# A decoder layer's tail: residual products in two parts, an earlier last turn, gate weights split ahead of the second norm, reordered low parts

### What does this kernel compute?

```python
    # end of _token_mix: o_att and o are the attention's and the recurrence's outputs
    y_hgrn = o.astype(h.dtype) @ w_pb
    g_att, g_hgrn = jnp.split(jax.nn.sigmoid(gates), N_BRANCH, axis=-1)
    return (g_att * y_att + g_hgrn * y_hgrn) @ w_o
...
def _swiglu(x, w_in, w_out):
    a, u = jnp.split(x @ w_in, 2, axis=-1)
    return (jax.nn.silu(a) * u) @ w_out
...
        h = _layer_norm(ALPHA * h + mix, ln2_g[i], ln2_b[i])
        h = _layer_norm(ALPHA * h + 0.5 * _swiglu(h, ffn2_w_in[i], ffn2_w_out[i]), ln3_g[i], ln3_b[i])
        h = h + jax.nn.sigmoid(h @ ple_w_gate[i]) * (p[i] @ ple_w_proj[i])
```

### Which lines change?

Four things change, all in the tail. (a) The residual products for norm 1, sixteen of 128 x 128, stood together behind both turns of `m`. Now the half for bank 0 stands ahead of the first `hgrn` unit, behind a wait until bank 0 is free, and the half for bank 1 between the two turns of `m`; GpSimd makes the scaled identities earlier for that. (b) The last gated rows are turned behind the first of the two `out` units of the step before, not behind the second. (c) Before, three gate units were split by ScalarE ahead of norm 2 (two of them by VectorE, the third inside the norm). Now ScalarE splits five ahead of it: one behind the last `in` unit, one behind the last gated rows' making, two behind their turn, one just before the norm; VectorE splits the first four ahead of the norm and the fifth inside. (d) In both norms the first pair is turned around: VectorE makes `y` from the bank first, ScalarE copies `T_hi` from it, and VectorE's splits inside a norm stand between the pairs (norm 1: behind the first `y`, the second and the third low part; norm 2: behind the second low part) and no longer ahead of all pairs.

```diff
--- before.py
+++ after.py
@@ -2207,10 +2207,12 @@
 
         setup, loaded, lb_ready, lb_expd = Step(sem("setup")), sem("loaded"), sem("lb_ready"), sem("lb_expd")
         main_done, main_free = sem("main_done"), sem("main_free")
+        K.hgrn_main_free = main_free
         q_sig_made, q_made, f_made, scanned, k_made = sem("q_sig_made"), sem("q_made"), sem("f_made"), sem("scanned"), sem("k_made")
         turn_done, turn_free = sem("turn_done"), [sem(f"turn_free{b}") for b in range(2)]
         level_done, chain = sem("level_done"), sem("chain")
         state_done, state_ready, out_done = sem("state_done"), sem("state_ready"), sem("out_done")
+        K.hgrn_states = state_done
         hg_sig, hg_made, squared, rms_done, inv_done = sem("hg_sig"), sem("hg_made"), sem("squared"), sem("rms_done"), sem("inv_done")
         pool_ready, normed = sem("pool_ready"), sem("normed")
         block = K.block
@@ -2656,6 +2658,7 @@
     ATT, HG_TURN, HGRN, MERGED, MIX, EMBED = attention_banks(), (5, 6), (7, 4), (5, 7), (0, 1), (2, 3)
     NORMED, IN, TURN, OUT, GATE = ((4, 5, 6, 7), (4, 5, 0, 1)), (0, 1), (2, 3), (6, 7), (2, 3)
     FINAL = OUT
+    BANK_0_USE = max(use for use, bank in enumerate(HGRN_BANKS) if bank == MIX[0])
     with ExitStack() as ctx:
         def sb(n, shape, dt=F32):
             return ctx.enter_context(nc.sbuf_tensor(f"tail_{n}", shape, dt))
@@ -2749,7 +2752,7 @@
                     yield "turn", s - 1
                 if kind == "in" and x == KT // 2 - 1:
                     yield "gate", s
-                if what == ("out", FFN_STEPS - 2, 1):
+                if what == ("out", FFN_STEPS - 2, 0):
                     yield "turn", FFN_STEPS - 1
 
 
@@ -2757,6 +2760,8 @@
         NORM_SPLITS = AT["in", 0, 1]
         FIRST_SPLITS = AT["in", 0, 0] + SPLIT_SLOTS - 1
         LATE_SPLITS = AT["gate", 0]
+        GATE_SPLITS = {("unit", AT["in", FFN_STEPS - 1, KT // 2 - 1]): 1, ("gate", FFN_STEPS - 1): 1, ("turn", FFN_STEPS - 1): 2}
+        READY_SPLITS = LATE_SPLITS + sum(GATE_SPLITS.values())
 
         def mixer_splits():
 
@@ -2770,10 +2775,13 @@
                     behind = 2
                 elif what == "unit" and AT["in", 0, KT // 2 - 1] < x < AT["out", FFN_STEPS - 2, 0]:
                     behind = min(LATE_SPLITS - split, x + SPLIT_SLOTS - split, 2 if x >= AT["in", 2, 2] and x % 2 else 1)
+                if (what, x) in GATE_SPLITS:
+                    assert split + behind >= LATE_SPLITS
+                    behind += GATE_SPLITS[what, x]
                 for _ in range(behind):
                     yield "split", split
                     split += 1
-            assert split == LATE_SPLITS
+            assert split == READY_SPLITS
 
         @block.scalar
         def _(act):
@@ -2792,6 +2800,10 @@
                 for x in (2, 3):
                     act.activation(xn[:, quarter(x)], ps[banks[1]][:, quarter(x - 2)], ACT.Identity, bias=shift[:, :], scale=rstd[:, :]).then_inc(xn_ready[1], 1)
                 for x in range(4):
+                    if x == 0:
+                        act.wait_ge(y_ready, 4 * n + 1)
+                        act.activation(T_hi[:, pair(0), :], y[:, pair(0), :], ACT.Copy).then_inc(T_high, 1)
+                        continue
                     act.wait_ge(xn_turned, 4 * n + x + 1)
                     for k in (2 * x, 2 * x + 1):
                         ins = act.activation(T_hi[:, k, :], ps[NORMED[n][x]][:, k % 2 * P:(k % 2 + 1) * P], ACT.Identity,
@@ -2841,12 +2853,11 @@
                         used(act, ("out", x - 2, 1))
                     act.activation(gT_hi[:, x % 2, :, :], ps[TURN[x % 2]][:, 0:FFN_COLS].rearrange("p (f q) -> p f q", f=2), ACT.Copy)\
                        .then_inc(gT_high, 1)
-            for u in range(LATE_SPLITS, LATE_SPLITS + 3):
-                split(u)
+            split(READY_SPLITS)
 
             act.activation(scratch[:, :], eps[:, 0:1], ACT.Sqrt)
             norm(1, OUT)
-            for u in range(LATE_SPLITS + 3, TAIL_UNITS):
+            for u in range(READY_SPLITS + 1, TAIL_UNITS):
                 split(u)
 
             act.activation(scratch[:, :], eps[:, 0:1], ACT.Sigmoid)
@@ -2856,10 +2867,11 @@
 
         @block.gpsimd
         def _(pool):
+            pool.wait_ge(K.hgrn_states, HEADS)
+            for n, scale in enumerate((ALPHA, 2 * ALPHA)):
+                pool.tensor_scalar(eye[:, n, :], ident[:, :], scale, None, ALU.mult).then_inc(eye_ready, 1)
             pool.wait_ge(pT_high, 1)
             pool.tensor_tensor(pT_lo[:, :, :], pT[:, :, :], pT_hi[:, :, :].bitcast(F32), ALU.subtract).then_inc(pT_ready, 1)
-            for n, scale in enumerate((ALPHA, 2 * ALPHA)):
-                pool.tensor_scalar(eye[:, n, :], ident[:, :], scale, None, ALU.mult).then_inc(eye_ready, 1)
 
         @block.vector
         def _(dve):
@@ -2867,7 +2879,7 @@
                 if u < TAIL_UNITS:
                     tail_split_lo(dve, K, u, w_hi[u % SPLIT_SLOTS], w_lo[u % SPLIT_SLOTS])
 
-            def norm(n, banks, meanwhile):
+            def norm(n, banks, between):
 
 
                 for h in range(2):
@@ -2882,17 +2894,23 @@
                        .then_inc(xn_ready[0], 1)
                     if x == 0:
                         dve.scalar_tensor_tensor(shift[:, :], mean_var[:, 0:1], -1.0, rstd[:, :], ALU.mult, ALU.mult).then_inc(scale_ready, 1)
-                for u in meanwhile:
-                    split(u)
                 for x in range(4):
-                    dve.wait_ge(T_high, T_parts(n) + x + 1)
+                    if x:
+                        dve.wait_ge(T_high, T_parts(n) + x + 1)
+                    else:
+                        dve.wait_ge(xn_turned, 4 * n + 1)
                     for k in (2 * x, 2 * x + 1):
                         ins = dve.tensor_scalar(y[:, k, :], ps[NORMED[n][x]][:, k % 2 * P:(k % 2 + 1) * P], cols[:, n + 1, 0, k:k + 1],
                                                 cols[:, n + 1, 1, k:k + 1], ALU.mult, ALU.add)
                     ins.then_inc(y_ready, 1)
+                    if ("y", x) in between:
+                        split(between["y", x])
+                    dve.wait_ge(T_high, T_parts(n) + x + 1)
                     dve.wait_ge(y_ready, 4 * n + x + 1)
                     dve.tensor_tensor(T_lo[:, pair(x), :], y[:, pair(x), :], T_hi[:, pair(x), :].bitcast(F32),
                                       ALU.subtract).then_inc(T_ready, 1)
+                    if ("low", x) in between:
+                        split(between["low", x])
 
             dve.memset(eps[:, 0:1], LN_EPS)
             dve.memset(eps[:, 1:2], 4 * LN_EPS).then_inc(eps_ready, 1)
@@ -2923,8 +2941,8 @@
                     split(MERGE_SPLITS)
             for u in range(MERGE_SPLITS + 1, NORM_SPLITS):
                 split(u)
-            norm(0, MIX, [NORM_SPLITS, NORM_SPLITS + 1])
-            for u in range(NORM_SPLITS + 2, FIRST_SPLITS):
+            norm(0, MIX, {("y", 0): NORM_SPLITS, ("low", 1): NORM_SPLITS + 1, ("low", 2): NORM_SPLITS + 2})
+            for u in range(NORM_SPLITS + 3, FIRST_SPLITS):
                 split(u)
             for what, x in mixer_splits():
                 if what == "split":
@@ -2939,10 +2957,8 @@
                     dve.wait_ge(gT_high, x + 1)
                     dve.tensor_tensor(gT_lo[:, x % 2, :, :], ps[TURN[x % 2]][:, 0:FFN_COLS].rearrange("p (f q) -> p f q", f=2),
                                       gT_hi[:, x % 2, :, :].bitcast(F32), ALU.subtract).then_inc(gT_ready, 1)
-            for u in range(LATE_SPLITS, LATE_SPLITS + 2):
-                split(u)
-            norm(1, OUT, [LATE_SPLITS + 2])
-            for u in range(LATE_SPLITS + 3, TAIL_UNITS):
+            norm(1, OUT, {("low", 1): READY_SPLITS})
+            for u in range(READY_SPLITS + 1, TAIL_UNITS):
                 split(u)
             dve.wait_ge(final_turned, 1)
             for h in range(2):
@@ -2995,10 +3011,10 @@
                     ins = pe.transpose(ps[bank][:, n * P:(n + 1) * P], src[:, (first + n) * P:(first + n + 1) * P], ident[:, :])
                 ins.then_inc(done, 1)
 
-            def residual(n, own, banks):
+            def residual(n, own, banks, tiles=range(KT)):
 
                 pe.wait_ge(eye_ready, n + 1)
-                for k in range(KT):
+                for k in tiles:
                     pe.matmul(ps[banks[k // 4]][:, k % 4 * P:(k % 4 + 1) * P], own(k), eye[:, n, :], start=k % 4 == 0, stop=False)
 
             def turn_norm(n):
@@ -3013,6 +3029,9 @@
             def embed_unit(k):
                 by_unit("embed", lambda k: (pT_hi[:, k, :], pT_lo[:, k, :]), EMBED, [k], PLE_TILES, None, 1)
 
+            own_rows = lambda k: K.own_h[:, k * OWN:(k + 1) * OWN]
+            pe.wait_ge(K.hgrn_main_free, BANK_0_USE + 1)
+            residual(0, own_rows, MIX, range(4))
             by_unit("hgrn", rows_of, HGRN, range(KT - 2), KT, 0, 1)
             by_half("hgrn", HGRN, KT - 2, 0, 1)
             pe.wait_ge(pT_ready, 1)
```

(2 more changed lines are left out.)

### What did one profiled run look like?

How to read it: one execution, slowest core, us unless ns; L and a number is a source line. 1 busy time by engine, 2 the same in 40 slices (tenths; PEclk the granted TensorE clock), 3 DMA queues, 4 the chain that set the end, 5 groups by cost and what they waited for, 6 DMA issues and landing times.

```text
span 1317.4 us, 17535 instructions; the slowest of 8 cores (1313.9 to 1317.4 us)
## 1 busy us (share of the span) xinstructions
PE 1297.3 (98%) x6475; PEld 1077.5 (82%) x6475; DVE 766.7 (58%) x1082; ACT 573.4 (44%) x907; POOL 381.7 (29%) x277
## 2 busy tenths in 40 slices
PE   9999999999999999999989999999999999999997
PEld 7878888888888878888868897988888888877885
DVE  5965455454545588877783333325553442289986
ACT  5523333333333344446684323224432121387875
POOL 0656565566554103040134422232132000010000
PEclk9999999999999999999999999999999999999999
DMA  7243333333244899745653123214411012399993
GB/s 226 66 147 124 128 137 102 114 119 130 90 134 139 203 266 325 238 133 166 198 189 124 64 65 113 81 33 128 156 49 38 27 57 88 129 297 324 339 325 118
DMA packets 78148, 195.27 MB, mean 148 GB/s; under 512 B 9456, under 2 KB 13936, under 8 KB 78064
## 3 DMA queue, kind: packets, MB, share of 16 engines
q1 hardware_dynamic: 76624, 189.44, 45.1%
q10 hardware_dynamic: 1440, 4.72, 1.2%
HBM read 167.65 MB, written 26.48 MB: 147 GB/s over the span
## 4 chain that ended last, share of the span: by engine, by line
PE 85%; DVE 6%; DMA 3%; ACT 2%; POOL 1%; issue 1%; SPq 1%; DVEq 0%; ACTq 0%; POOLq 0%
PE bank L1572 23%; PE bank L165 16%; PE bank L167 16%; PE bank L166 16%; PE bank L2962 2%; PE bank L2966 2%; PE bank L2963 2%; DMA ffn_x<-in_xT 1%; DVE hT_lo L2638 1%; PE bank L2566 1%; PE bank L2553 1%; DMA ffn_out_raw<-s_rows 1%; DVE w_lo L2638 1%; DMA w_raw<-in_units 1%; PE bank L2527 1%
## 5 line engine op out<-in xcount | busy, mean ns | idle before, releaser
L148 DVE TENSOR_TENSOR w_lo<-w_raw,w_hi 128x1024 fp32r<-128x1024 f32 (+1 forms) x106 | 121.5, 1153 | 139.3 <-ACT w_hi L1510 117.5
L165 PE MATMUL bank<-w_hi,hT_hi 128*128 128x512 f32 x436 | 172.0, 395 | 2.1 <-DVE hT_lo L1184 2.0
L167 PE MATMUL bank<-w_hi,hT_lo 128*128 128x512 f32 x436 | 170.0, 390 | 0.0
L166 PE MATMUL bank<-w_lo,hT_hi 128*128 128x512 f32 x436 | 169.7, 389 | 0.0
L1572 PE MATMUL bank<-hT_hi,w_hi 128*128 128x512 f32 (+2 forms) x448 | 160.3, 358 | 0.0
L1572 PE MATMUL bank<-hT_lo,w_hi 128*128 128x512 f32 (+2 forms) x448 | 158.2, 353 | 0.0
L1572 PE MATMUL bank<-hT_hi,w_lo 128*128 128x512 f32 (+2 forms) x448 | 157.4, 351 | 0.0
L165 PEld LDWEIGHTS bank<-w_hi,hT_hi 128*128 128x128 f32 x436 | 81.9, 188 | 20.3 <-DVE w_lo L148 2.4
L1572 PEld LDWEIGHTS bank<-hT_hi,w_hi 128*128 128x128 f32 x448 | 84.4, 188 | 15.0 <-issue 4.7
L167 PEld LDWEIGHTS bank<-w_hi,hT_lo 128*128 128x128 f32 x436 | 81.8, 188 | 17.2
L166 PEld LDWEIGHTS bank<-w_lo,hT_hi 128*128 128x128 f32 x436 | 81.9, 188 | 16.4
(11 more groups left out here) (415 smaller groups left out, 2968.9 us busy)
## 6 DMA issues: line engine op xcount, KB each, us to landing
w_raw<-in_units SPq DMA_DIRECT2D x138, 512.0 KB, 5.0
acc<-in_units SPq DMA_DIRECT2D x36, 512.0 KB, 18.1
more_raw<-in_units SPq DMA_DIRECT2D x36, 512.0 KB, 18.1
g_rows<-ffn_tiles SPq DMA_DIRECT2D x43, 256.0 KB, 3.8
w_raw<-in_units SPq DMA_DIRECT2D x34, 256.0 KB, 8.3
s_rows<-ffn_s_tile SPq DMA_DIRECT2D x29, 256.0 KB, 2.0
w_raw<-s_rows SPq DMA_DIRECT2D x24, 256.0 KB, 4.0
w_raw<-g_rows SPq DMA_DIRECT2D x22, 256.0 KB, 6.2
```

Source lines behind the costliest of these rows:

```text
L148: dve.tensor_tensor(self.lo[:, ring_slot(u), 0:width], tile, self.hi[:, ring_slot(u), 0:width].bitcast(F32), ALU.subtract).then_inc(self.r ...
L165: pe.matmul(out, s_hi, m_hi, start=start and x == 0, stop=False, skip_group_check=onto)
L166: pe.matmul(out, s_hi, m_lo, start=False, stop=False, skip_group_check=onto)
L167: last = pe.matmul(out, s_lo, m_hi, start=False, stop=stop and x == n - 1, skip_group_check=onto)
```

### What were the times without the change?

| | |
|---|---|
| time, median of 3 runs (lowest to highest) | 1321.18 us (1321.17 to 1321.25) |
| profiled execution, its own time | 1319.24 us |
| its span, slowest core (all: 1313.9 to 1317.4) | 1317.4 us |
| TensorE busy | 1297.3 us (98%) |
| VectorE busy | 766.7 us (58%) |
| ScalarE busy | 573.4 us (44%) |
| chain that ended last, TensorE's share | 85% |
| the same, VectorE's share | 6% |
| granted clock, all cores | 0.999 to 1.0 |

### What was predicted before the run?

TensorE, busy 98% of the span, was taken as the bound, so only its waits could be won. 0.95 us up to norm 2 plus 1.4 us in the gate units gave 2.35 us, near 1318.8 us, range 1318.1 to 1320.2.

### Faster or slower?

New time over old: 0.9978, so close to no change.

| | before | after |
|---|---|---|
| time, median of 13 runs each | 1320.81 us | 1317.47 us |
| ratio, with its 95% interval | | 0.9978 (0.9969 to 0.9986) |
| profiled execution, its own time | 1319.24 us | 1317.35 us |
| its span, slowest core (all) | 1317.4 us (1313.9 to 1317.4) | 1315.5 us (1310.8 to 1315.5) |
| tail of a core, mean of the profile's eight | 152.23 us | 149.37 us |

The change made the kernel faster by 0.22%, about 2.9 us. The interval stands for 1.8 to 4.1 us: that the kernel became faster is shown, but whether by more than 0.2% (2.64 us) is not. In some executions the cores of one die show a lower granted clock and the time is up to 160 us longer (1480.26 us before, 1417.15 and 1402.83 us after); the ratios and all that is said of scatter and of stretches leave these out, the medians count them.

A forecast was written before the change was run, and what follows sets the result against it.

The forecast's parts named there:

- what comes ahead of the gate units: Tail up to norm 2: its start some 0.95 us earlier, norm 1's 0.3 us included, as VectorE's statistics begin sooner.
- The term for the gate units: Gate units after norm 2: both TensorE waits go, 0.65 us and 0.75 us with the restarts, 1.4 us in all.
- TensorE can only win where it waits for another engine: Whole tail: TensorE runs nearly without gaps, so only its few waits for VectorE or ScalarE can be won.
- The residual products win 0 to 0.1 us: Before the second mix unit: VectorE's splits set its start, so products filling two waits of 1.8 us win 0 to 0.1.
- Norm 1 wins 0.3 us: Norm 1: TensorE waits of 0.59 and 0.47 us become a shorter one for the last low part, 0.3 us.
- The last out step starts earlier: End of the out steps: rows turned a unit sooner let the last step start 0.8 us earlier.
- The gate split ahead of the turned rows: Before the last out step: a gate split of 1.2 us cuts the turned rows' lead from 1.1 to 0.8 us.
- A late load of the fourth or fifth gate unit: Before norm 2: loads 2 us late lose the 2.35 us, 4 to 5 us late end near 1323.9; slower 0.04.

### Why was the prediction wrong in size, and in what it took to hold norm 2?

The forecast was 1318.8 us, 2.35 us less than 1321.18, with a range from 1318.1 to 1320.2. Measured were 1317.47 us against 1320.81, ratio 0.9978. The main cause of the gain is that TensorE no longer waits inside the gate units: the stretch from the first gate product to the final turn fell from 9.97 to 8.35 us. With the gate splits and the norms' order both put back it took 9.97 us again, and the tail (from VectorE's first `hgrn_out` row to ScalarE's first `gates` row behind the gate units; 152.2 us before) took 150.6 us instead of 149.2. Second is the earlier turn, worth 1.0 us: with it alone put back, the tail took 150.2 us.

The step that failed is the forecast of what comes ahead of the gate units, 0.95 us. The first gate product came 1.40 us earlier in the tail, because the start of norm 2 follows the end of the out steps and not VectorE's statistics. The term for the gate units was too small as well, 1.4 us for a measured 1.62.

- **TensorE can only win where it waits for another engine.** Right. All that was won, but for 0.2 us, is a wait that stood in the profile.
- **The residual products win 0 to 0.1 us, as VectorE's splits set the second mix unit.** Right. With all sixteen products back in their place and the identities still written early the tail stays at 149.2 us on five cores. On the other three it is 149.4, because TensorE works at a slower pace through the mix units there, as it does on some cores of the kernel before as well. After the change a wait of 1.30 us for VectorE's split stands where the products were. What the forecast missed came with them: 0.19 us up to norm 1. GpSimd's two identity writes took 2.74 us beside VectorE's three splits (3.71 us); written earlier they took 1.02 us, and the splits 3.52. The Trainium skill says the same of the cause (SBUF — State Buffer, "SBUF: two separate sides"): VectorE with two inputs from SBUF and a GpSimd operation that reads SBUF exclude one another from a shared port. The trace agrees: VectorE loses 0.19 us and GpSimd 1.7 us, and each of the two writes ends about 0.4 us behind the end of a split (at 1170.85 and 1172.07 us, the splits at 1170.45 and 1171.69).
- **Norm 1 wins 0.3 us.** Too much: 0.12 us. The last low part lets TensorE go earlier, but the next unit's split stands right behind it on VectorE, and TensorE waits again at once. A reordering of work on an engine that is busy throughout moved its waits here and shortened them little.
- **The last out step starts earlier, and norm 2 by 0.95 us, norm 1's 0.3 included.** Too little, and for a wrong reason. Up to norm 1's aggregate and through norm 1 0.3 us were won. The turn then won 0.88 us up to the end of the out steps, and 0.24 us more came between there and the first gate product, 1.40 us in all. I took VectorE's statistics to set norm 2. They began 1.65 us earlier in the tail, but TensorE's own eleven warm-up products stand ahead of the turns of `xn`: these come 2.51 to 2.53 us behind the start of the warm-up products, on one core 2.51 us although ScalarE's root of the statistics is 0.16 us later there. Before, they came 2.57 us behind it, so that the late statistics cost at most 0.06 us. Of the 0.24 us the earlier turn makes 0.12 us (with it alone put back the stretch takes 4.28 us, against 4.16 changed and 4.40 before).
- **The gate split ahead of the turned rows costs part of the turn's gain.** Right in kind: 0.3 us were named, 0.33 us were measured.
- **In the gate units 1.4 us go.** Right in kind, too small in size: 1.62 us. The lost time was read from the gaps between products, 0.65 and 0.75 us; the restart after each costs another 0.1 us, which the two figures were meant to hold (the next product starts 0.31 to 0.33 us later instead of 0.23).
- **A late load of the fourth or fifth gate unit could hold the norm and lose it all.** Such a load held the fifth split on two cores, for 0.82 and 0.77 us. It cost nothing that can be seen (4.16 and 4.18 us from the warm-up products to the first gate product, as on the other cores), since the warm-up products cover it. In the mixer, though, the same two cores lost 0.6 and 0.8 us, with ScalarE waiting for loads ahead of the gated rows; this was seen as well with the gate splits and order put back (2.1 us on one of eight), and on no core before the change or with another part put back. Whether the change makes such delays more frequent stays open.
- **Time and range.** The terms add up to 2.35 us, the tail gained 3.0: 0.45 us more ahead of the gate units and 0.22 us more in them. The base moved too, by 0.37 us, from 1321.18 us (three runs) to 1320.81 (thirteen), and the remaining 0.3 us are within the scatter. Runs of one kernel scatter by over 2 us; a lower end only 0.7 us below the forecast was too tight for a sum with errors of that size.

By steps the 3.0 us are these: 0.19 us for the identities; 1.36 us for the earlier turn, as long as the gate splits and the norms' order are those of the kernel before (152.17 to 150.62 us, less the 0.19); and 1.45 us net for these two on top.

The two parts of the gate gain depend on each other. With the order changed but the splits as before, VectorE meets the fourth gate unit only behind the last low part. TensorE then waits 1.84 us, and the tail takes 151.4 us on four cores and 153.0 on four, worse than with both put back (150.6). With the splits ahead but the old order it takes 150.0 us.

### What carries over to other kernels?

In this kernel, work that was moved off an engine's path won only what the next event on the path allowed: look up which engine releases the instruction behind it. When weights must be split by an engine that is also busy in a norm, prepare them ahead of the norm first; here only then did reordering inside the norm pay. For changes of some microseconds in a kernel whose runs scatter by two, compare the stretch that was changed on all cores' timelines.

### What did the hardware show beyond that?

- With the gate splits alone put back, a wait of TensorE of 1.84 us (with a small one of 0.18 us ahead of it) was followed, on four of eight cores, by 3.2 to 3.4 us at a granted clock of 0.50, beginning 0.2 to 1.5 us after work had gone on; it cost 1.6 us, nearly as much as the wait. On the other four cores the same wait left the clock at 1.00, and why stays open. The waits of 0.5 to 0.6 us among the gate units of the other kernels, and that of 0.9 us ahead of the last out step, were followed by a clock of 1.00. The Trainium skill (TensorE: Matmul & The Clock Gate, "What's actually happening") tells of the same two levels, the lower one for an engine that has been idle. The trace agrees on the level, 0.50 on four cores behind the wait, but four others with the same idle time did not fall.
- GpSimd and VectorE slow each other: 1.02 us became 2.74 us for two writes of 128 x 128, and three splits grew from 3.52 to 3.71 us.
- A 128 x 512 product starts 0.229 us behind the one before it on most cores and 0.233 us on a few in the mix units, at a granted clock of 1.00 on both: 0.18 us in a tail. The cause is not shown.
